# A gated linear attention stage: decay projection over three-way bf16 splits stacked along the contraction, and one logarithm of the row norm moved ahead

**Trace summary.** How to read it: one execution, slowest core, us unless ns; L and a number is a source line. 1 busy time by engine, 2 the same in 40 slices (tenths; PEclk the granted TensorE clock), 3 DMA queues, 4 the chain that set the end, 5 groups by cost and what they waited for, 6 DMA issues and landing times.

```text
span 2514.7 us, 47558 instructions; the slowest of 8 cores (2484.6 to 2514.7 us)
## 1 busy us (share of the span) xinstructions
PE 2283.9 (91%) x15531; PEld 1293.5 (51%) x15792; DVE 1530.7 (61%) x1681; ACT 1172.2 (47%) x2155; POOL 967.9 (38%) x726
## 2 busy tenths in 40 slices
PE   3799999899999989999799999986999889999987
PEld 1244844344484434656346666542565536666653
DVE  1874631577463145554358998867455427988876
ACT  3630321433032144666146666644666406666653
POOL 2410023210002332333138888732233306888860
PEclk9799999999999999999899999998999999999999
DMA  9467261794726084210657897686131085887765
GB/s 193 97 127 195 80 159 18 231 213 76 203 75 160 17 236 150 49 37 1 181 149 129 127 142 124 128 233 207 44 60 26 21 256 98 136 138 125 122 150 209
DMA packets 352539, 321.99 MB, mean 128 GB/s; under 512 B 290720, under 2 KB 290848, under 8 KB 352304
## 3 DMA queue, kind: packets, MB, share of 16 engines
q1 hardware_dynamic: 329600, 240.78, 37.3%
q0 software_dynamic: 22704, 78.16, 19.1%
HBM read 258.63 MB, written 67.11 MB: 130 GB/s over the span
## 4 chain that ended last, share of the span: by engine, by line
PE 69%; DMA 14%; ACT 7%; issue 5%; DVE 2%; POOL 1%; SPq 0%; ACTq 0%; DVEq 0%; POOLq 0%
PE bank L881 21%; PE bank L1288 12%; PE bank L1056 8%; DMA xs_scratch<-arena 6%; PE bank L1274 5%; PE bank L1124 5%; PE bank L1305 4%; PE bank L975 4%; PE bank L1322 4%; DMA arena<-xs_scratch 3%; DMA wr<-ada_w 2%; PE bank L1111 1%; DMA arena<-x 1%; DMA wr<-pool_waT 1%; PE bank L859 1%
## 5 line engine op out<-in xcount | busy, mean ns | idle before, releaser
L1974 DVE TENSOR_TENSOR_SCAN arena<-arena,bank 128x2048 f32<-128x2048 f32 (+15 forms) x256 | 603.1, 2405 | 104.2 <-ACT arena L1653 104.2
L755 POOL TENSOR_TENSOR arena<-arena 128x2176 bf16<-128x2176 f32 x128 | 488.3, 3815 | 285.7 <-DVE arena L1974 283.5
L881 PE MATMUL bank<-hT,wr 128*128 128x512 bf16 x2476 | 573.9, 382 | 12.5 <-ACT hT L1460 4.5
L1056 PE MATMUL bank<-yT,ow 128*128 128x512 bf16 x2004 | 461.8, 385 | 25.0 <-DVE arena L1859 21.5
L1653 ACT ACTIVATE arena<-bank 128x512 f32<-128x512 f32 (+3 forms) x640 | 337.2, 539 | 215.7 <-PE bank L1305 135.7
L881 PEld LDWEIGHTS bank<-hT,wr 128*128 128x128 bf16 x2560 | 250.9, 99 | 299.0 <-issue 18.1
L1288 PE MATMUL bank<-hT,wr 128*128 128x512 bf16 x1476 | 381.4, 380 | 5.9 <-ACT tt L1681 2.4
L1056 PEld LDWEIGHTS bank<-yT,ow 128*128 128x128 bf16 x2048 | 201.2, 99 | 277.5 <-issue 50.7
L1859 DVE SCALAR_TENSOR_TENSOR arena<-bank,abT,arena 128x512 f32<-128x512 f32 x240 | 173.9, 748 | 255.8 <-PE bank L1056 96.6
L1288 PEld LDWEIGHTS bank<-hT,wr 128*128 128x128 bf16 x1536 | 144.9, 98 | 156.3 <-issue 5.3
L1305 PE MATMUL bank<-arena 128*128 128x512 bf16 (+3 forms) x592 | 201.2, 346 | 23.5 <-ACT arena L1645 12.4
(11 more groups left out here) (151 smaller groups left out, 2840.1 us busy)
## 6 DMA issues: line engine op xcount, KB each, us to landing
arena<-xs_scratch SPq DMA_DIRECT2D x120, 512.0 KB, 7.8
xs_scratch<-arena SPq DMA_DIRECT2D x96, 512.0 KB, 6.7
wr<-odd_in_w POOLq DMA_DIRECT2D x56, 512.0 KB, 8.2
arena<-x SPq DMA_DIRECT2D x51, 512.0 KB, 7.9
wr<-even_in_w POOLq DMA_DIRECT2D x32, 512.0 KB, 9.9
wr<-ada_w POOLq DMA_DIRECT2D x24, 512.0 KB, 14.9
out<-arena SPq DMA_DIRECT2D x24, 512.0 KB, 3.0
ow<-even_out_w POOLq DMA_DIRECT2D x8, 1024.0 KB, 26.7
```

Of the source, the lines that this page charges most:

```text
L755: e.tensor_tensor(self.w[m % 3], self.P[m % NP][:, 1:PW + 1], self.P[m % NP][:, 0:PW], op=ALU.subtract).then_inc(s.q_w, 1)
L881: mm = e.matmul(pb[:, :], w[:, kc, :], self.hT[:, kc, tg * 512:(tg + 1) * 512], start=(kc == 0), stop=(kc == 7))
L1056: mm = e.matmul(self.banks[obanks[n % nb]][:, :], self.ow[:, j, c * 128:(c + 1) * 128], self.yT[:, j, tg * 512:(tg + 1) * 512], start=(j = ...
L1974: e.tensor_tensor_scan(row, row, bass.AP(one.tensor, one.offset, [[512, 128], [0, hi - lo]]), 1.0, op0=ALU.mult, op1=ALU.mult).then_inc(s. ...
```

**Timings so far.**

| what | before |
|---|---|
| time, median of 3 runs | 2522.24 us (2513.69 to 2661.22) |
| the profiled execution's own time | 2516.51 us |
| span of its slowest core, core 0 | 2514.7 us (cores: 2484.6 to 2514.7) |
| mean granted TensorE clock of core 0 | 0.97 |
| TensorE busy | 2283.9 us, 91% |
| VectorE busy | 1530.7 us, 61% |
| ScalarE busy | 1172.2 us, 47% |
| GpSimd busy | 967.9 us, 38% |
| stage of the first sequence's linear attention, 960 to 1205 us | TensorE 232.01, VectorE 122.25, ScalarE 150.53, GpSimd 78.15 us busy of 245 |
| stage of the second, 1750 to 1985 us | TensorE 223.43, VectorE 118.29, ScalarE 146.29, GpSimd 73.74 us busy of 235 |

**Reference program.**

```python
def odd_layer(x, c, ...):
    h, gate_res = ada_modulate(x, c, norm_g, ada_w, ada_b)
    gq, gk, gv, glr, sq, sk, sv, gate = _split(h @ in_w, ODD_SIZES)   # glr: 16 columns
    log_a = jax.nn.log_sigmoid((glr @ gate_w + gate_b).astype(jnp.float32)) / GLA_TAU
    yc = gla(heads(gq), heads(gk), heads(gv), heads(log_a))           # 4 heads
    yc = rmsnorm(yc, gla_norm_g).reshape(B_, S, GLA_VW)
    yd = stick_breaking(...)
    y = jnp.concatenate([yc, yd], axis=-1) * jax.nn.silu(gate)
    return x + gate_res * (y @ out_w)

def gla(q, k, v, log_a):
    bcum = jnp.cumsum(la, axis=2)                  # inside chunks
    q_dec = qf * jnp.exp(bcum); k_inv = kf * jnp.exp(-bcum)
    k_end = kf * jnp.exp(b_last[:, :, None] - bcum)
    att = jnp.where(mask, jnp.einsum('bnthk,bnshk->bnhts', q_dec, k_inv), 0.0)
    # o = att @ v + q_dec @ state; state = exp(b_last) * state + k_end @ v
```

**Patch.** The low-rank weights are repeated eight times across the columns, so that the projection gives the 16 rows eight times over 128 partitions. ScalarE copies them out as bf16; VectorE makes the float32 remainder from the PSUM bank, writes its bf16 value to partitions 32 to 63, and what is left after that to partitions 96 to 127. The decay weights are split into three bf16 terms by GpSimd once at the start, and seven small DMAs stack them in 16-row blocks to match (one block stays zero). The decay projection is then one bf16 matmul over 128 rows instead of a float32 one over 16. The mask of the attention becomes bf16. ScalarE's order in a round changes from "first gate: exp, ln, exp; norm: ln, exp" to "first gate: exp; norm: ln; first gate: ln, exp; norm: exp".

```diff
@@ -133,6 +133,9 @@
         self.abias = sb("abias", [128, 2, 24], F32)
+        self.gwr = self.junk[0:16, :].bitcast(F32)
+        s0, s1 = (v[0:16, :].bitcast(BF16) for v in self.sg)
+        self.gwt = [s0[:, 0:512], s0[:, 512:1024], s1[:, 0:512]]
         self.scT = sb("scT", [128, 8, NSEQ], BF16)
@@ -140,9 +143,9 @@
         self.ar_off = 0
-        self.M1f = cv([128], F32)
-        self.gw = cv([512], F32, part=16); self.gb4 = cv([4], F32); self.negb = cv([4], F32)
-        self.wglr = cv([8, 16], BF16); self.cst = cv([128], F32)
+        self.M1 = cv([128], BF16)
+        self.gws = cv([512], BF16); self.gb4 = cv([4], F32); self.negb = cv([4], F32)
+        self.wglr = cv([8, 128], BF16)
         const_end = self.ar_off
@@ -178,7 +181,8 @@
         self.rmask = cv([512], F32)
-        self.glrT = cv([S], F32, part=16)
+        self.glr3 = cv([S], BF16)
+        self.glrR = [cv([512], F32) for _ in range(NG)]
         self.e1 = cv([512], F32); self.sp = cv([512], F32); self.Bc = cv([512], F32); self.rsb = cv([512], F32)
@@ -390,7 +396,7 @@
             if i == 4:
-                e.dma_start(out=self.gw, in_=d["gla_gate_w"]).then_inc(s.gwl, 16)
+                e.dma_start(out=self.gwr, in_=d["gla_gate_w"]).then_inc(s.gwl, 16)
                 e.dma_start(out=self.gb4, in_=d["gla_gate_b"]).then_inc(s.gbl, 16)
@@ -398,6 +404,9 @@
             self.sp_front(e, 0, i)
+        e.wait_ge(s.q_gw, 6)
+        for k, t in ((0, 0), (1, 1), (2, 0), (3, 1), (4, 2), (6, 0), (7, 1)):
+            e.dma_start(out=self.gws[16 * k:16 * k + 16, :], in_=self.gwt[t]).then_inc(s.gws, 16)
         e.wait_ge(s.p_g, 8)
@@ -656,19 +666,33 @@
     def pool_odd_consts(self, e):
-        s, d, t = self.s, self.d, self.cst
+        s, d, t = self.s, self.d, self.ident_f[:]
         e.dma_start(out=self.wglr.rearrange("p a b -> p (a b)"), in_=d["odd_in_r"]).then_inc(s.wgl, 16)
-        e.memset(self.M1f, 1.0).then_inc(s.q_odd, 1)
+        e.memset(self.gws, 0.0).then_inc(s.q_gw, 1)
+        e.wait_ge(s.gwl, 16)
+        e.tensor_copy(self.gwt[0], self.gwr).then_inc(s.q_gw, 1)
+        e.wait_ge(s.q_gw, 2)
+        e.tensor_tensor(self.gwr, self.gwr, self.gwt[0], op=ALU.subtract).then_inc(s.q_gw, 1)
+        e.wait_ge(s.q_gw, 3)
+        e.tensor_copy(self.gwt[1], self.gwr).then_inc(s.q_gw, 1)
+        e.wait_ge(s.q_gw, 4)
+        e.tensor_tensor(self.gwr, self.gwr, self.gwt[1], op=ALU.subtract).then_inc(s.q_gw, 1)
+        e.wait_ge(s.q_gw, 5)
+        e.tensor_copy(self.gwt[2], self.gwr).then_inc(s.q_gw, 1)
+        e.wait_ge(s.const, 3)
+        e.memset(t, 1.0).then_inc(s.q_odd, 1)
         e.wait_ge(s.q_odd, 3)
-        e.affine_select(self.M1f, self.M1f, pattern=[[1, 128]], compare_op=ALU.is_ge, fill=0.0, base=0,
+        e.affine_select(t, t, pattern=[[1, 128]], compare_op=ALU.is_ge, fill=0.0, base=0,
                         channel_multiplier=-1).then_inc(s.q_odd, 1)
-        e.wait_ge(s.q_odd, 2)
+        e.wait_ge(s.q_odd, 4)
+        e.tensor_copy(self.M1, t).then_inc(s.q_odd, 1)
+        e.wait_ge(s.q_odd, 5)
         e.memset(t, 0.0).then_inc(s.q_odd, 1)
-        e.wait_ge(s.q_odd, 5)
+        e.wait_ge(s.q_odd, 6)
...
                         ).then_inc(s.q_odd, 1)
-        e.wait_ge(s.q_odd, 6)
+        e.wait_ge(s.q_odd, 7)
         e.tensor_copy(self.NEGm[:], t).then_inc(s.q_odd, 1)
@@ -1079,7 +1103,7 @@
         e.wait_ge(s.const, 3)
-        e.wait_ge(s.gwl, 16)
+        e.wait_ge(s.gws, 16 * 7)
         e.wait_ge(s.wgl, 16)
@@ -1091,7 +1115,7 @@
             for kc in range(8):
-                mm = e.matmul(banks[GLR_BANKS[b][tg]][0:16, :], self.wglr[:, kc, :], self.hT[:, kc, tg * 512:(tg + 1) * 512],
+                mm = e.matmul(banks[GLR_BANKS[b][tg]][:, :], self.wglr[:, kc, :], self.hT[:, kc, tg * 512:(tg + 1) * 512],
                               start=(kc == 0), stop=(kc == 7))
@@ -1103,19 +1127,19 @@
             rg, h, tg = 16 * b + r, r // NG, r % NG
-            e.wait_ge(s.a_glr, 4 * b + (tg if h == 0 else 3) + 1)
+            e.wait_ge(s.d_g3, 8 * b + 2 * (tg if h == 0 else 3) + 2)
             if r >= 1:
...
                 e.wait_ge(s.a_nl, rg - 2)
-            e.matmul(banks[0][:, :], self.gw[0:16, h * 128:(h + 1) * 128], self.glrT[0:16, tg * 512:(tg + 1) * 512],
+            e.matmul(banks[0][:, :], self.gws[:, h * 128:(h + 1) * 128], self.glr3[:, tg * 512:(tg + 1) * 512],
                      start=True, stop=True).then_inc(s.p_la, 1)
...
             if r == 0 and hv == 0:
-                e.wait_ge(s.a_glr, 4 * b + 4)
+                e.wait_ge(s.d_gr, 4 * b + 4)
             elif rg > 0 or hv > 0:
@@ -1516,6 +1540,8 @@
+        if b == 0:
+            e.wait_ge(s.gws, 16 * 7)
         for i in range(NT):
@@ -1564,7 +1590,7 @@
             e.wait_ge(s.p_glr, 4 * b + tg + 1)
-            e.activation(self.glrT[0:16, tg * 512:(tg + 1) * 512], banks[GLR_BANKS[b][tg]][0:16, :], AF.Copy).then_inc(s.a_glr, 1)
+            e.activation(self.glr3[:, tg * 512:(tg + 1) * 512], banks[GLR_BANKS[b][tg]][:, :], AF.Copy).then_inc(s.a_glr, 1)
         def gv(r, hv):
@@ -1573,13 +1599,21 @@
-        def gate(j, v2):
+        def gate(j, v2, steps=(0, 1)):
             n = 2 * (16 * b + j) + v2
             sg = self.sg[v2]
+            if 0 in steps:
+                gate_in(n, v2, sg)
+            if 1 in steps:
+                gate_rest(n, sg)
+
+        def gate_in(n, v2, sg):
             e.wait_ge(s.p_gg, n + 1)
...
             e.activation(sg[:], banks[1 if v2 == 0 else 4][:, :], AF.Exp, scale=-1.0).then_inc(s.a_gs, 1)
+
+        def gate_rest(n, sg):
             e.wait_ge(s.a_gs, 2 * n + 1)
@@ -1624,11 +1658,12 @@
             if j >= 0:
-                gate(j, 0)
+                gate(j, 0, (0,))
                 e.wait_ge(s.p_N, jg + 1)
...
                 e.activation(self.rsb, banks[0][:, :], AF.Ln, scale=1.0 / 256, bias=EPS).then_inc(s.a_nl, 1)
+                gate(j, 0, (1,))
                 e.wait_ge(s.a_nl, jg + 1)
@@ -1889,8 +1924,22 @@
         e.wait_ge(s.q_rm, 2 * (b + 1))
-        M1 = self.M1f
+        M1 = self.M1
         M4 = bass.AP(M1.tensor, M1.offset, [list(M1.ap[0]), [0, 4], [1, 128]])
+
+        def rest(tg):
+            e.wait_ge(s.a_glr, 4 * b + tg + 1)
+            e.tensor_tensor(self.glrR[tg], banks[GLR_BANKS[b][tg]][:, :], self.glr3[:, tg * 512:(tg + 1) * 512], op=ALU.subtract
+                            ).then_inc(s.d_gr, 1)
+
+        def terms(tg):
+            g = self.glr3[:, tg * 512:(tg + 1) * 512]
+            R = self.glrR[tg]
+            e.wait_ge(s.d_gr, 4 * b + tg + 1)
+            e.tensor_copy(g[96:128, :], R[96:128, :]).then_inc(s.d_g3, 1)
+            e.tensor_copy(g[32:64, :], R[32:64, :])
+            e.wait_ge(s.d_g3, 8 * b + 2 * tg + 1)
+            e.tensor_tensor(g[96:128, :], R[96:128, :], g[96:128, :], op=ALU.subtract).then_inc(s.d_g3, 1)
@@ -1922,6 +1971,10 @@
+        rest(0)
+        terms(0)
+        for tg in range(1, NG):
+            rest(tg)
         for j in range(-2, 16):
@@ -1955,6 +2008,9 @@
                 e.tensor_tensor_scan(self.Bc, self.rmask, self.sp, 0.0, op0=ALU.mult, op1=ALU.add).then_inc(s.d_B, 1)
+            if j == -2:
+                for tg in range(1, NG):
+                    terms(tg)
         gates(15)
@@ -2058,7 +2114,7 @@
         "odd_in_w": np.stack([k_major(w) for w in odd]),
-        "odd_in_r": k_major(Od[:, 2048:2064]),
+        "odd_in_r": k_major(np.tile(Od[:, 2048:2064], (1, 8))),
         "gla_gate_w": f(inputs["gla_gate_w"][0]),
```

More of the change, by code:

```diff
@@ L102, in __init__ @@
         inp("sgu_norm_g", [D]); inp("sgu_wT", [128, 1024]); inp("sgu_b", [8 * 128]); inp("even_out_w", [2, 128, 8192])
-        inp("odd_in_w", [28, 128, 2048]); inp("odd_in_r", [128, 128]); inp("gla_gate_w", [16, 512])
+        inp("odd_in_w", [28, 128, 2048]); inp("odd_in_r", [128, 1024]); inp("gla_gate_w", [16, 512])
         inp("gla_gate_b", [128, 4]); inp("odd_out_w", [2, 128, 8192])
@@ L276, in semaphores @@
         s.q_odd = sem("pool_odd_const"); s.gwl = sem("gw_dma"); s.gbl = sem("gb4_dma"); s.wgl = sem("wglr_dma")
+        s.q_gw = sem("pool_gate_w_terms"); s.gws = sem("gate_w_terms_dma"); s.d_gr = sem("dve_glr_rest")
+        s.d_g3 = sem("dve_glr_terms")
         s.q_rm = sem("pool_reset_mask")
@@ L551, in pool_program @@
             self.wload(e, ("ada", 0, n))
-        e.memset(self.cst, 1.0).then_inc(s.q_odd, 1)
+        e.memset(self.ident_f[:], 1.0).then_inc(s.q_odd, 1)
         e.wait_ge(s.q_odd, 1)
-        e.tensor_copy(self.ones_b[:], self.cst).then_inc(s.q_odd, 1)
+        e.tensor_copy(self.ones_b[:], self.ident_f[:]).then_inc(s.q_odd, 1)
         e.iota(self.iot, pattern=[[1, 16]], base=1, channel_multiplier=0,
@@ L578, in pool_program @@
         idf = self.ident_f
+        e.wait_ge(s.q_odd, 2)
         e.memset(idf[:], 0.0).then_inc(s.const, 1)
@@ L2000, in build @@
     def build(self):
-        self.N_ODD_CONST = 8
+        self.N_ODD_CONST = 9
         with self.nc.Block() as block:
```

**Effect.** Change in run time: -0.68%.

| what | before | after |
|---|---|---|
| time, median of 6 runs each | 2517.6 us (2513.69 to 2661.22) | 2503.1 us (2495.97 to 2687.73) |
| ratio of after to before | | 0.9932, 95% interval 0.9912 to 0.9953 |
| span of the slowest core in the profile | 2514.7 us | 2496.1 us (core 4; cores 2481.7 to 2496.1) |
| mean granted TensorE clock of that core | 0.97 | 0.971 |

The ratio is 17 us of 2517.6 (12 to 22 by the interval). Ratios leave out executions in which the cores of a die ran at a lower granted clock, medians do not, and as the one profile of the splits alone is such an execution, its rows are taken from core 4, on the die whose clock stayed at 0.97.

What follows compares the result with a forecast made beforehand. The prediction took TensorE to bound the kernel in the gated linear attention stage. From 2522 us it subtracted 25 for the rounds and added 4 for the sequence starts: 2501 us, range 2486 to 2520.

Steps and rivals of the forecast that it cites:

- 0.28 us of waiting and 0.85 us of passes: Ahead of the values: no wait for the logarithm, one bf16 pass of 0.24 us for 1.09; values 1.13 us sooner.
- 0.9 us a round: Key projection waits for VectorE's gate product, ending at 1057.90 against a start at 1058.82; 28 x 0.9 = 25 us gained.
- the moved logarithm: ScalarE's logarithm of the row norm, two activations earlier, frees the bank sooner and ends TensorE's 0.28 us wait.
- the starts of the sequences lose 2 us each: Second group's terms come behind the first cumulative sum; values start about 2 us later, 4 us over both sequences.
- 1.40 us from a row of core 0: At a sequence's start, the second decay projection's two passes of 1.64 us become 0.24.
- The rival: Moved logarithm delays the gate product 0.6 us in 32 rounds, starts cost 6 us: about 2547 us; no separate chance given.

**Why the prediction was nearly right.**

The main cause of the gain: the decay projection, which TensorE runs once in each round of the linear attention, takes one bf16 pass instead of a float32 matmul, and this shortens a round of a stage that TensorE bounds from 14.09 to 13.31 us. The kernel with the bf16 splits alone, ScalarE in its old order, has the same 13.31 us a round and a ratio to before of 0.9926 (0.9896 to 0.9956); the whole change has 0.9932 (0.9912 to 0.9953), or 17 us less. The attention mask in bf16 is not part of the gain: VectorE makes it in 0.69 us in both kernels, and the gate product behind it starts 2.28 us after the attention matmul in both.

*Forecast: TensorE could gain 0.28 us of waiting and 0.85 us of passes a round, 1.13 in all.* About right as the price of the pieces. From the start of the projection to the start of the values it is 1.05 us with float32 (in the timeline of the kernel before with only ScalarE's order changed) and 0.21 with bf16 (in the changed kernel's). The wait was worth 0.33 us, and the bf16 projection also starts 0.10 us sooner behind the state update than the float32 one did (0.22 against 0.32 us), so the values start 0.65 us after the attention matmul instead of 1.92: 1.27 us sooner, of which 0.78 us are left at the keys. The Trainium skill, "FP8 and Floating Point Precision", section "TensorE Precision Notes", states that a true float32 matmul is four passes through the array. By that rule it would cost 4 x 0.21 = 0.84 us (an estimate); the trace shows two matmul records and more time, 1.05 us.

*Forecast: the key projection can't follow fully, as it waits for VectorE's first gate product, which hangs on the attention mask; so 0.9 us a round.* Right in mechanism: in the changed kernel 0.22 us of waiting for that product stands ahead of the key projection in nearly every round, and with the mask put behind the product the key projection starts 2.80 instead of 3.11 us after the attention matmul. The mask is only part of what the product hangs on: freed of its 0.69 us, the product came 0.32 us sooner, as VectorE then waited for a matmul of the state update. The 0.9 us was a term mis-sized: it set the key projection at the product's end, but the start comes 0.14 us behind it (1047.57 + 0.69 = 1048.26, start 1048.40). The measured gain is 0.78 us a round, 22.1 us over the two sequences instead of 25.

*Forecast: the moved logarithm counts for part of the gain.* The sum did not take the parts asunder, and the runs do. Alone, in the kernel before, it shortens a round by 0.33 us (13.76) and brings the time to 0.9957 (0.9927 to 0.9987) of before, as in that kernel nothing else stops TensorE there. Beside the bf16 projection it brings nothing that can be measured: either TensorE waits 0.28 us for the logarithm ahead of the projection, or it waits for the gate product ahead of the keys, and the keys start 3.11 us after the attention matmul both ways.

*Forecast: the starts of the sequences lose 2 us each, since the second group's terms come behind the first cumulative sum.* Right in mechanism, too small in size: the starts lose 2.8 us in the first sequence and 4.0 in the second, 6.8 instead of 4 (all as the mean of the cores). In the first sequence the delay itself was priced well: the second projection came 3.3 us later, where 3.4 were forecast, and the terms, priced at 0.5 us each, took 0.42, 0.42 and 0.69. What was too large was what the shorter projection gives back. The forecast took 1.40 us from a row of core 0, where the granted clock was 0.63 in that stretch (972.2 to 973.7 us); as the mean of the cores the time from that projection to the values fell from 1.17 to 0.35 us, 0.8 only, and 0.3 us more were lost between the values and the first attention matmul. The last of the three terms runs on 32 partitions and takes as long as the remainder over 128: it is the elements in a partition that cost. The Trainium skill, "VectorE: DVE Perf Modes", section on the TRN2 errata, gives (N + 151) / 0.96 ns for a float32 tensor_tensor, 691 ns at 512 elements, and the trace's 0.69 us agrees. What the forecast left out is the second sequence: there the copies wait for stores, in both kernels, so that the first remainder and terms, which in the first sequence hide behind TensorE's low-rank matmuls, are in the open as well. TensorE waits 5.91 us ahead of the first projection instead of 3.10 (core 4 in both), and that projection comes 2.7 us later (mean of the cores). With the second group's terms moved ahead of the sum the two starts shrink by 2.7 us together, 1.9 and 0.8; in the second sequence 0.9 us of what the projection gained was lost again, as TensorE's granted clock then stayed at 0.50 into the keys and queries.

*The rival: the moved logarithm delays the gate product by an activation in each round, about 2547 us.* It did not come: the product starts 2.28 us after the attention matmul in the changed kernel (1045.29 to 1047.57), with the old order of ScalarE as well (1045.02 to 1047.30), and in the kernel before (1054.93 to 1057.21). VectorE's own queue sets it, not ScalarE.

The sum was 21 us less, and 15.3 are found in the trace, 17 (12 to 22) by the runs. The two errors, 3 us in the rounds and 3 in the starts, add up. That the forecast of 2501 us comes within 2 us of the measured 2503.1 is in part luck: it set out from 2522 us, the median of three runs, where six give 2517.6, and this lower base made up for the gain that did not come.

What is open: how far TensorE's own work would let a round shrink. With the attention mask between VectorE's two gate products, or behind both, a round is 13.20 us, and both times the output matmuls come just behind GpSimd's copy of the third state; no run brought that copy forward. TensorE's steps alone, added up from start to start where none of them waits, come to about 12.8 us (an estimate from these timelines), and the first round of a sequence, where VectorE has no gate product to make yet, took 12.71 and 12.92 us on core 4 of the changed kernel.

**What to carry to other kernels.**

Two waits in one round of a bound engine need not add: ask of each whether the engine, freed there, would meet the next one before the round is over. Here 0.33 us alone became nothing beside a larger gain. And work that a faster form needs ahead of a loop belongs in the sum by itself, for each time the loop is entered and with what it waits for there: it took back 6.8 of 22.1 us.

**What the runs showed of the hardware.**

A float32 matmul with only 16 rows of contraction and 512 columns held TensorE for 1.05 us, five times the 0.21 us of the bf16 one over 128 rows that took its place. No run has a bf16 matmul over 16 rows beside it, so what filling the rows costs by itself is not shown; the low-rank matmuls, bf16 over 128 rows and with as many columns, follow each other at 0.22 us as well. The low-rank matmuls with 128 output partitions instead of 16 took the same time (7.07 us for 32 in the timelines of the kernel before and of the one with the terms moved), as did ScalarE's copy of their result (0.59 us of 16 partitions, 0.60 of 128).

After TensorE's wait of 4.72 us at the start of the changed kernel's first sequence, 16 value matmuls took 3.62 us at a granted clock of 0.50, the level of 1.2 GHz, against 1.91 at 1.00, or 2.4 GHz, in a steady round. They did so in the kernel before as well (3.59 us at 0.50, after a wait of 0.93 us), so the longer wait did not make the slow stretch new.
